# Hybrid attention and RWKV-7 layer on eight cores: gathers split between two engines, and projection panels moved into the levels of a triangular inverse

### What does this kernel compute?

```python
h = rms_norm(x, pre_mix_g); proj = h @ w_in
q, k, v, (rr, kr, vr, wd, ad, gd), gates = split(proj)       # z = z + (z_prev - z) * rwkv_shift for the six
gates = sigmoid(gates + gate_bias)
y_attn = sink_window_attention(q, k, v, sinks, rel_bias)     # window of 2 chunks of 64 frames
# RWKV-7: 16 heads of 64, for each frame
s_kk = einsum('bhij,bhj->bhi', S, -kk_t)
S = S * w_t + s_kk * (kk_t * a_t) + v_t * k_t                # outer products
y = einsum('bhij,bhj->bhi', S, r_t)
y_rwkv = (group_norm(y) + bonus) * (sigmoid(gd) @ w_gate_up)
merged = gates[0] * (y_attn @ w_branch[0]) + gates[1] * (y_rwkv @ w_branch[1])
x = x + rms_norm(merged @ w_out, post_mix_g)
x = x + rms_norm(square(relu(rms_norm(x, pre_ffn_g) @ w_ff_up)) @ w_ff_down, post_ffn_g)
```

### What was edited?

1. Of the twelve gathers of diagonal blocks (1,024, 768 and 256 elements in 32 partitions), GpSimd takes the four of the first half of the heads and half of those of the second half; ScalarE keeps the other four.
2. The transposed token factors of score blocks 4 to 7 are no longer made between the scores: TensorE makes them between the panels of the second r job, and ScalarE evicts them after its gathers.
3. ScalarE copies the transposed inverse (XS) and makes the masked copies ahead of the gates; it evicts GA and applies gate A after that, between levels.
4. GB leaves its place ahead of the levels: its panels are cut into halves between levels from slot 0, and BA follows from slot 15. The first level waits for half of the masked copies only.
5. XS and stmp change their places in memory, the `once` buffers are used once, and one free room of the later panels waits for one panel more.
6. Slab 5 is rounded and split a step earlier, and in the state loop the decay product is made after both additions of a chunk.

```diff
@@ -150,11 +150,11 @@
     RA = [at_kib(f"RA{C}", [16, P], 136 + 8 * C if C < 3 else 58) for C in range(4)]
     UL = [(at_kib(f"UL{2 * C}", [16, CH], 10 + 4 * C), at_kib(f"UL{2 * C + 1}", [16, CH], 26 + 4 * C))
           for C in range(4)]
-    XS = at_kib("XS", [2, NBLK, BLK, BLK], 106)
+    XS = at_kib("XS", [2, NBLK, BLK, BLK], 102)
     m_own0, m_own = at_kib("m_own0", [2 * NBLK], 207.5), at_kib("m_own", [NBLK], 207.5625)
     Tt = at_kib("Tt", [4, 528], 42)
     diag = at_kib("diag", [2, 4, 8, 32], 26)
-    stmp = at_kib("stmp", [D], 114)
+    stmp = at_kib("stmp", [D], 192)
     Q16 = [at_kib(f"Q16_{i}", [16, CH], 102 + 8 * i) for i in range(2)]
     Q32 = [at_kib(f"Q32_{i}", [16, CH // 2], 114 + 2 * i) for i in range(2)]
     SV = [at_kib(f"SV{i}", [16, HD], 106 + 4 * i) for i in range(2)]
@@ -178,7 +178,7 @@
-    rooms = [(136, "ul_mm", 4), (144, "ul_mm", 4), (42, "ul_mm", 4), (168, "panel_mm", 2), (160, "panel_mm", 4),
+    rooms = [(136, "ul_mm", 4), (144, "ul_mm", 4), (42, "ul_mm", 4), (168, "panel_mm", 3), (160, "panel_mm", 4),
              (50, "ul_mm", 8), (58, "ul_mm", 8), (70, "bk_mm", 4), (78, "bk_mm", 8), (118, "v_mm", 8), (86, "bk_mm", 12),
              (94, "bk_mm", 14), (126, "v_mm", 16), (102, "y_mm", 2), (110, "y_mm", 2), (152, "y_mm", 2), (176, "y_mm", 2)]
     tail = [at_kib(f"panel{k}", [2 * D], k) for k, _, _ in rooms]
...
@@ -284,8 +284,7 @@
     n_parts = [2 if k >= 4 else 1 for _, k, _ in units]
     job_slots = 2 * KC - 1
     unit_slot = [sum(n_parts[:u]) for u in range(len(units) + 1)]
-    BA_AT = 11
-    assert unit_slot[-1] - unit_slot[BA_AT] >= job_slots
+    assert unit_slot[-1] >= job_slots * (BB_J - GB_J)
     AT_TR, AT_O, RB_AT, BON_AT, G_AT = (5, 6), 8, (10, 13), 16, (18, 20)
     BK_AT = (4, 7, 9, 12, 14, 15, 17)
...
@@ -438,11 +434,25 @@
             pool.wait_ge(S("kb"), m + 1)
             TT(kpo[:, m, :], tmp["kS"][:, OWN:T], tmp["ka"][:, OWN:T], ALU.mult).then_inc(S("kpo"), 1)
-        pool.wait_ge(S("atok_mm"), 8)
+        def gather(n, hh, g, c0, c1):
+            rows, s0 = slice(32 * g, 32 * g + 32), 32 * (g % 2)
+            nc.gpsimd.tensor_copy(diag[rows, hh, c0:c1], Asc[rows, c0:c1, 8 * hh:8 * hh + 8, s0:s0 + 32]) \
+                .then_inc(S("diag_pool"), 1)
+            pool.wait_ge(S("diag_pool"), n + 1)
+
+        pool.wait_ge(S("asc_ev"), 4)
+        pool.wait_ge(S("kpo"), KC)
+        for g in range(4):
+            gather(g, 0, g, 0, 4)
+        pool.wait_ge(S("atok_mm"), 4)
         ms(XS[:, 0].rearrange("p a b c -> p (a b c)"), 0.0).then_inc(S("xs_init"), 1)
         pool.wait_ge(S("xs_init"), 1)
         ms(XS[:, 0].rearrange("p a b c -> p a (b c)")[:, :, 0:BLK * BLK:BLK + 1], 1.0).then_inc(S("xs_init"), 1)
-
+        pool.wait_ge(S("xs_init"), 2)
+        for n, c0, c1, done in ((4, 0, 3, 7), (6, 3, 4, 8)):
+            pool.wait_ge(S("asc_ev"), done)
+            for g in range(2, 4):
+                gather(n + g - 2, 1, g, c0, c1)
         mixes = 0
         for i in range(2):
@@ -467,6 +477,7 @@
             mixes += 1
         pool.wait_ge(S("x_back"), 4)
+        pool.wait_ge(S("atok_mm"), 8)
         for s in range(2):
             ms(Q16[s][:].rearrange("p a b -> p (a b)"), 0.0).then_inc(S("xs_init"), 1)
         pool.wait_ge(S("r_done"), 2)
@@ -650,6 +661,13 @@
         spread_norms(4)
+        def factor_tokens(i):
+            hh, C = head_half[i]
+            after(pe, "at_ev", i)
+            for mm_ in range(4):
+                r = tr(bank(4)[:, P * mm_:P * mm_ + P], atl[:, 4 * hh + mm_, P * C:P * C + P], ident[:])
+            r.then_inc(S("atok_mm"), 1)
+
         for i, (hh, C) in enumerate(head_half):
             if i >= 2:
                 pe.wait_ge(S("asc_ev"), i - 1)
@@ -676,20 +694,20 @@
                                atl[64 * e:64 * e + 64, m, P * C + CH * o:P * C + CH * o + CH],
                                bk[64 * e:64 * e + 64, 2 * C + o, m, :], start=True, stop=True)
             r.then_inc(S("sc_mm"), 1)
-            after(pe, "at_ev", i)
             if i == 0:
                 pe.wait_ge(S("ss"), 2)
-            for mm_ in range(4):
-                r = tr(bank(4)[:, P * mm_:P * mm_ + P], atl[:, 4 * hh + mm_, P * C:P * C + P], ident[:])
-            r.then_inc(S("atok_mm"), 1)
+            if i < 4:
+                factor_tokens(i)
             if i == 2:
                 spread_norms(6)
         def piece(i):
-            j, i = BA_J, i - unit_slot[BA_AT]
-            if not 0 <= i < job_slots:
+            j, i = GB_J + i // job_slots, i % job_slots
+            if j == BB_J:
                 return
+            if i == 1:
+                combine(j - 1)
             if i == 0:
                 panel_mm(first_panel[j])
             else:
@@ -719,7 +737,9 @@
                     piece(unit_slot[u] + x // part)
         combine(Q_J)
-        run(R_J + 1, last=False)
+        for i in range(4):
+            factor_tokens(4 + i)
+            panel_mm(first_panel[R_J + 1] + i)
         pe.wait_ge(S("q_ev"), 1)
         pe.wait_ge(S("sc_ev"), 8)
         pe.wait_ge(S("asc_ev"), 8)
@@ -733,7 +753,7 @@
         combine(R_J)
         panel_mm(first_panel[GD_J])
         combine(R_J + 1)
-        run(GA_J, GB_J, behind=GD_J, last=False)
+        run(GA_J, behind=GD_J, last=False)
         def attention(u):
@@ -782,16 +802,17 @@
                 r.then_inc(S("rb_mm"), 1)
         for u, (pair, k, s) in enumerate(units):
-            if u == 1:
-                combine(GB_J)
             if k < 5:
                 if k == 0:
                     after(pe, ("ul_ev", "ul_ev_late")[s], 4 * pair)
                     if u == 0:
+                        pe.wait_ge(S("xt_ev"), 5)
+                        pe.wait_ge(S("x_back"), 4)
+                        pe.wait_ge(S("at_soft"), 2)
                         pe.wait_ge(S("x_ev"), 4)
+                    if u == 1:
                         pe.wait_ge(S("xt_ev"), 9)
-                        pe.wait_ge(S("at_soft"), 2)
                 else:
                     pe.wait_ge(S("lv_ev"), 16 * pair + (4 * (k - 1) + 2 * s + 2 if k < 4 else 13 + s))
@@ -1022,8 +1043,7 @@
             act.wait_ge(S("k_sh"), m + 1)
             after(act, "ss_mm", m // 4)
             A(sq[m % 4][:], tmp["kS"][:], ACT.Square, scale=col("k_k", m)).then_inc(S("sq"), 1)
-            if m > 0:
-                w_hi(4 + 2 * m)
+            w_hi(4 + 2 * m if m > 0 else 5)
             if m + 1 < KC:
                 factors(m + 1)
             if m == KC - 1:
@@ -1032,7 +1052,8 @@
                 head_roots(1)
             act.wait_ge(S("nv"), m + 2)
             A(vb[:, :, m, :], nv[:].rearrange("p (c t) -> p c t", c=NCH), ACT.Copy, scale=col(OM_V, m)).then_inc(S("v_sc"), 1)
-            w_hi(5 + 2 * m)
+            if m > 0:
+                w_hi(5 + 2 * m)
             if m == 2:
                 act.wait_ge(S("kv_mm"), 1)
                 A(ktok[:], bank(6)[:, 0:P].rearrange("p (g d) -> p g d", g=2).unsqueeze(2).to_broadcast([P, 2, 2, HD]), ACT.Copy).then_inc(S("kv_ev"), 1)
@@ -1050,31 +1071,35 @@
         evict(R_J)
-        def gather(hh, g, c0, c1):
+        def gather(g, c0, c1):
             rows, s0 = slice(32 * g, 32 * g + 32), 32 * (g % 2)
-            A(diag[rows, hh, c0:c1], Asc[rows, c0:c1, 8 * hh:8 * hh + 8, s0:s0 + 32], ACT.Copy).then_inc(S("diag"), 1)
+            A(diag[rows, 1, c0:c1], Asc[rows, c0:c1, 8:16, s0:s0 + 32], ACT.Copy).then_inc(S("diag"), 1)
+
+        def factors_out(i):
+            hh, C = head_half[i]
+            act.wait_ge(S("atok_mm"), i + 1)
+            A(RA[C][:, 8 * hh:8 * hh + 8, 0:CH].rearrange("p (e m) j -> p e m j", e=2),
+              bank(4).rearrange("p (m e j) -> p e m j", m=4, e=2), ACT.Copy).then_inc(S("at_ev"), 1)
         act.wait_ge(S("slab_mm"), NSLAB)
         for i, (hh, C) in enumerate(head_half):
             act.wait_ge(S("sc_ev"), i + 1)
             A(Asc[:, C, 8 * hh:8 * hh + 8, :], bank(2 * (i % 2), 2).rearrange("p (h n s) -> p h n s", h=8, n=2)[:, :, 0, :],
               ACT.Copy).then_inc(S("asc_ev"), 1)
-            act.wait_ge(S("atok_mm"), i + 1)
             if i == 0:
                 act.wait_ge(S("v_sh"), KC)
-            A(RA[C][:, 8 * hh:8 * hh + 8, 0:CH].rearrange("p (e m) j -> p e m j", e=2),
-              bank(4).rearrange("p (m e j) -> p e m j", m=4, e=2), ACT.Copy).then_inc(S("at_ev"), 1)
-            if 4 <= i < 6:
-                for g in range(2):
-                    gather(0, 2 * (i - 4) + g, 0, 4)
+            if i < 4:
+                factors_out(i)
             if i == 6:
                 act.wait_ge(S("asc_ev"), 7)
-                for g in range(4):
-                    gather(1, g, 0, 3)
+                for g in range(2):
+                    gather(g, 0, 3)
         act.wait_ge(S("asc_ev"), 8)
-        for g in range(4):
-            gather(1, g, 3, 4)
+        for g in range(2):
+            gather(g, 3, 4)
+        for i in range(4, 8):
+            factors_out(i)
         act.wait_ge(S("bias_in"), 32)
```

(39 more changed lines are left out.)

### What does the profiler show before the change?

The page is one execution under the profiler, slowest core; times in us unless marked ns, Lnnn a source line. Parts: engine busy times, 40 slices in busy tenths (PEclk is TensorE's granted clock), DMA queues, the critical chain, the costliest instruction groups (busy, mean ns, idle before and its releaser), DMA issues.

```text
span 435.2 us, 9489 instructions; the slowest of 8 cores (426.9 to 435.2 us)
## 1 busy us (share of the span) xinstructions
PE 356.3 (82%) x4074; PEld 219.2 (50%) x4074; DVE 230.9 (53%) x389; ACT 177.3 (41%) x312; POOL 35.1 (8%) x85
## 2 busy tenths in 40 slices
PE   0799999999999968958567877977776875999993
PEld 0575777676665453712357643666665332333331
DVE  1957796568752744994497583255667125000003
ACT  2957886498624369113624102345554011111001
POOL 7101111101010001411300000000000000000000
PEclk9999999999999999987696998689999895999997
DMA  7984530926315863369301339466564999999950
GB/s 182 264 237 82 91 98 11 299 77 193 97 51 164 222 209 105 92 192 299 137 5 64 101 102 299 166 198 220 159 182 140 312 324 367 337 330 333 336 219 24
DMA packets 42698, 79.65 MB, mean 183 GB/s; under 512 B 3424, under 2 KB 25344, under 8 KB 42656
## 3 DMA queue, kind: packets, MB, share of 16 engines
q1 hardware_dynamic: 38688, 76.26, 55.8%
q10 hardware_dynamic: 3968, 2.79, 3.3%
HBM read 77.69 MB, written 1.05 MB: 181 GB/s over the span
## 4 chain that ended last, share of the span: by engine, by line
PE 66%; DVE 14%; ACT 7%; issue 7%; DMA 4%; ACTq 1%; DVEq 0%; SPq 0%
PE PS L526 23%; PE PS L490 20%; PE PS L714 3%; PE PS L814 3%; DVE SV L1555 2%; DMA once<-w_in 2%; PE PS L523 2%; DMA xs<-xT 2%; PE PS L617 1%; PE PS L842 1%; PE PS L544 1%; PE PS L838 1%; DVE wS L1539 1%; PE PS L541 1%; PE PS L869 1%
## 5 line engine op out<-in xcount | busy, mean ns | idle before, releaser
L490 PE MATMUL PS<-r1h,whi 128*128 128x512 f32 x136 | 56.3, 414 | 14.6 <-DVE wlo L1282 14.5
L490 PE MATMUL PS<-r1l,whi 128*128 128x512 f32 x136 | 54.1, 397 | 0.0
L490 PE MATMUL PS<-r1h,wlo 128*128 128x512 f32 x136 | 54.0, 397 | 0.0
L938 ACT ACTIVATE ytmp<-PS 128x512 f32<-128x512 f32 (+2 forms) x14 | 8.1, 576 | 90.2 <-PE PS L526 78.8
L490 PEld LDWEIGHTS PS<-r1h,whi 128*128 128x128 f32 x136 | 26.2, 193 | 28.5 <-DVE wlo L1282 13.6
L526 PE MATMUL PS<-panel,hf 128*64 128x512 f32 x128 | 31.0, 641 | 1.7 <-issue 1.7
L490 PEld LDWEIGHTS PS<-r1h,wlo 128*128 128x128 f32 x136 | 26.2, 193 | 5.8
L490 PEld LDWEIGHTS PS<-r1l,whi 128*128 128x128 f32 x136 | 26.3, 193 | 5.4 <-issue 0.2
L526 PE MATMUL PS<-panel,f 128*64 128x512 f32 x128 | 27.9, 593 | 0.0
L1282 DVE TENSOR_TENSOR wlo<-raw,whi 128x1024 fp32r<-128x1024 f32 x17 | 20.7, 1216 | 4.4 <-ACT whi L931 4.3
L931 ACT ACTIVATE whi<-raw 128x1024 fp32r<-128x1024 f32 x17 | 17.8, 1047 | 10.9 <-DMA raw<-w_in 10.9
(11 more groups left out here) (248 smaller groups left out, 667.3 us busy)
## 6 DMA issues: line engine op xcount, KB each, us to landing
panel<-w_up SPq DMA_DIRECT2D x16, 1024.0 KB, 12.4
panel<-w_down SPq DMA_DIRECT2D x16, 1024.0 KB, 17.6
ring<-w_in SPq DMA_DIRECT2D x26, 512.0 KB, 6.0
raw<-w_in SPq DMA_DIRECT2D x16, 512.0 KB, 6.5
ring<-w_br SPq DMA_DIRECT2D x8, 512.0 KB, 4.7
panel<-w_br SPq DMA_DIRECT2D x4, 1024.0 KB, 9.4
panel<-w_out SPq DMA_DIRECT2D x4, 1024.0 KB, 7.0
once<-w_in SPq DMA_DIRECT2D x6, 512.0 KB, 9.3
```

What stands on the lines that cost most here:

```text
L490: r = mm(bank(bank_), w[n % 3][:, kc, :], x[:, kc, :], start=(kc == 0 and k == 0), stop=(kc == KC - 1 and k == 2))
L938: A(ytmp[j % 2][0:k, 0:ncol], acc_of(j)[0:k, 0:ncol], ACT.Copy).then_inc(S("job_ev"), 1)
```

### What were the times without the change?

| | us |
|---|---|
| median of three runs | 437.65 (437.43 to 446.25) |
| profiled execution, its own time | 436.93 |
| span of its slowest core (core 7) | 435.2 |
| spans of the eight cores | 426.9 to 435.2 |
| busy in the span: TensorE / VectorE / ScalarE / GpSimd | 356.3 / 230.9 / 177.3 / 35.1 |
| scores | 145.9 to 163.6 |
| substitution on VectorE | 173.5 to 193.9 |
| levels and UL of the first pair | 212.9 to 244.0 |
| levels and UL of the second pair | 244.0 to 286.3 |

### What happened to the run time?

New time over old: 0.9644, so faster.

| | before | after |
|---|---|---|
| median of six runs, us | 444.56 (437.43 to 469.14) | 429.56 (420.17 to 432.58) |
| profiled execution, its own time | 436.93 | 420.17 |
| span of its slowest core | 435.2 | 418.4 |

The ratio of after to before is 0.9644, 95% interval 0.9608 to 0.968. Some executions of either kernel had a die at a lower clock for part of the time; they raise both medians and the ratio leaves them out. Taken from the two fastest executions before (437.43 and 437.65 us), the ratio is worth 15.6 us, which puts the changed kernel at about 422 us; the gain is about twice the 8 us that the sum had forecast.

A forecast was written before the change was run, and what follows sets the result against it. One dependent chain was taken to set the order from the scores to the first level. Shorter entry -14, panels in the levels +10, state loop -3.5 and slab rounding -0.5 gave -8: 429.5 us, range 423.5 to 435.5.

The forecast's parts named there:

- the sum: Whole kernel: -14 for gathers and entry, +10 for panels in the levels, -3.5 state loop, -0.5 slab rounding, together -8 us.
- a time within 2% of the old one: Whole kernel: chance 0.52, against 0.45 for faster by over 2% and 0.03 for slower by over 2%.
- The gathers: Scores to substitution: sharing gathers with GpSimd and moving late factors ends the substitution 3 to 7 us earlier.
- slab 5: Slab rounding done earlier: worth at most 0.9 us, entered in the sum as 0.5.
- The entry to the levels: Substitution end to level 0: without gate and job 10 us remain, a gain of 9; with the gathers 12 to 16.
- What the panels cost in the first pair: First stretch of levels: added panel halves partly hide, as VectorE is busy 18.69 of 22 us; cost 5 to 8 us.
- The step that failed: the second pair: Second pair of levels: panel halves in all 31 slots, 11 formerly free, and two combines more cost 3 to 4 us.
- The state loop: State loop: the 0.69 us decay product, put behind both additions, leaves the path in about five chunks, saving 3.4 us.
- The tail: End of the kernel: moves as it is, with no gain or cost of its own.
- The way it might have been slower: GpSimd copies of 3 us delay the second transpose and low-clock panels stretch the levels by 16 us, ending at 443 us.

### Why was the prediction right, and where its sum fell short?

**The main cause.** The chain from the scores to the first level of the inverse is shorter: level 0 starts 15.9 us earlier (210.7 to 194.8, medians of the cores). The first pair of levels, filled with the second gate job's panels, gives 7.0 of that back, so it is done 8.8 us earlier. Two parts that each lie on that chain bring most of it. With all gathers back on ScalarE the second transpose started 5.1 us and level 0 6.5 us later, and the kernel was 6.1 us slower; with the first gate put back ahead of the transposed copy level 0 started 5.7 us later and the median core span was 6.4 us longer (by the ratio 4.2 us slower, with two intervals that just overlap). The third big share is the state loop: with the decay product put back between the two additions the loop took 3.4 us more. The last is the second pair of levels, 2.4 us shorter, against the forecast.

**The direction and the mechanism** were right: no engine had much less to do (TensorE was busy 356.3 us before and 352.4 after, ScalarE 177.3 and 171.0), and the gain came from what stood in line on ScalarE ahead of dependent work. The size was not: about 8 us were forecast and 15.6 measured, and a time within 2% of the old one had been called slightly likelier than a faster one. That the median of all executions, 429.56 us, falls on the forecast 429.5 is luck; the ratio puts the changed kernel at about 422 us, below the range of 423.5 to 435.5.

**The gathers.** Forecast was an earlier substitution by 3 to 7 us, for the gathers and the late factors together, if a GpSimd copy of 1,024 elements took 1.1 to 2 us. It took 1.03, as ScalarE's did (1.05), and the second transpose came 7.7 us earlier: 5.1 of that are the gathers, 0.6 is an earlier start of the scores (145.1 to 144.5, of at most 0.9 forecast for slab 5), and 2.1 are left, by difference, for the factors moved behind the scores, for which the forecast had no price of its own. The substitution ended 8.6 us earlier, as it also took 0.9 us less (22.4 to 21.5).

**The entry to the levels.** 12 to 16 us were forecast together with the gathers, 15.9 were measured, but two errors cancel in that. The substitution came 8.6 us earlier, more than the 3 to 7 forecast. What remains behind it, counted as 10 us, is what the trace shows (184.7 to 194.8), but the forecast took it off the 19 us of the slowest core; the median core had 17.4 us there, so the gain was 7.3 us and not 9.

**What the panels cost in the first pair.** 5 to 8 us were forecast, 7.0 measured (31.1 to 38.0 us). The reason, that VectorE sets the pace and part of the panels hides, was only half right. In the levels proper, where VectorE set the pace before (busy 18.7 us of 21.7), the stretch grew by 2.0 us (21.7 to 23.7). The rest is in the two UL units behind (9.4 to 14.2), where TensorE sets the pace: its busy time grew from 7.2 to 10.9 us, at a granted clock of 0.76 in place of 1.00, and its pauses from 2.0 to 3.2 us. Moving the job paid little by itself: with its panels back ahead of the levels level 0 came 8.4 us later and the first pair was 6.5 us shorter, and the kernel took 1.1 us more, which the intervals don't separate from nothing. So the move was not what brought the gain. It does take the panels out of the way of the entry: with them ahead, TensorE of core 0 reached level 0 nine microseconds after the masked copies were done.

**The step that failed: the second pair.** 3 to 4 us more were forecast for it; the pair took 2.4 us less (40.6 to 38.3). Two things were wrong. First, the slots: the forecast had all 31 filled where 11 had been free, and two combines more. The code has 32 slots, of which 15 were filled before and 30 after (the 11 is the unit at which BA started, slot 14), and nearly all the added panels are in the first pair. In the second pair the trace has 13 panel halves before and 14 after (52 and 56 matmuls of 128x256), and two combines before and three after. One half (0.65 to 1.12 us) and one combine (0.66 to 1.11) make 1.3 to 2.2 us, not 3 to 4. Second, the step took the rest of the stretch as fixed, and it is not. TensorE was busy as long as before (31.9 and 31.8 us) although it had the more to do, as the granted clock of the stretch went from 0.87 to 0.91, and its pauses without anything that the views show it waiting for fell from 8.8 to 5.9 us a core. Those pauses are waits of TensorE for its own instructions (the last section has the packets), and they go with weight loads: with the first five late panels held back until the levels were done they fell to 2.5 us and the pair took 32.3 us. Why the changed kernel meets fewer of them wasn't tried and stays open; its panels land at other points of the instruction stream. This step is 6 us of the 7 that the sum of 8 fell short of the 14.9 us of the medians; 2 more are the entry, which had been put at 14, less 0.6 for the state loop and 0.5 for the first pair.

**The state loop.** 3.4 us were forecast for five chunks of 0.69; a chunk went from 5.76 to 5.04 us, the loop from 50.5 to 47.6 (2.9 us), and with the product put back it took 3.4 us more.

**The tail** moved as it was: 98.0 us before and after from the first yB to the end, with the DMA engines busy for 90% or more of most of it.

**The way it might have been slower** (GpSimd copies of 3 us, and panels that stretch the levels by 16 us) met neither condition: 1.03 us and 7.0 us.

The trace agrees with what the Trainium skill says on its page "SBUF — State Buffer", section "Who interferes with whom": a VectorE instruction with at most one input in SBUF, outside the modes that use both ports, does not get in the way of GpSimd. VectorE's transpose took 1.98 us while GpSimd copied and 1.95 without. It agrees on the other side too, two inputs of VectorE against GpSimd's reads. GpSimd's instructions of 128x256 that work on r took 0.61 us where no two-input product of the substitution ran beside them, and 1.82 us where such products ran for 1.35 us of their time; all six of them in a core took 5.4 us before and 8.2 in the changed kernel, where they fell beside the later, longer products.

### What carries over to other kernels?

When an engine hands a dependent chain one short copy, look at what stands in its instruction order ahead of that copy: a gate of 1.75 us cost 5.7 us here, since it brought its own wait for another engine with it. Work that fills a stretch (panels between levels) is nearly free where another engine sets the pace and costs its full time where its own does, so price each stretch by itself. Count the slots and the work of each stretch from the trace and not from a constant of the code. And where TensorE pauses with nothing to wait for, look at the loads in flight and at the packets of its instruction queue before counting the stretch as fixed.

### What was not expected of the hardware?

- **TensorE pauses for its instructions, longer beside weight loads.** In the second pair each core lost 8.8 us before, 5.9 after, 2.5 with five 1 MB panels held back, and 7.5 with 640 KB loaded there in addition. The trace shows the DMA engines close to full in such a pause: 0.8 to 1.0 busy in nearly every slice from 221 to 224.6 us, with branch panels and the low-rank gate's weights in flight. The Trainium skill, page "Runtime: NRT & Kernel Launch", section "Instruction fetch mechanics", says that the sequencer fetches its instructions through a DMA queue of its own in blocks of 16 KiB and that the cost of a block boundary is "mostly hidden". The page of the profile lists 32 packets of an instruction queue, 0.52 MB, about one for every 256 of TensorE's 8,204 instructions. Their times in the trace show that here the cost is not hidden. In core 0 after, the packet before the pause of 3.73 us (222.08 to 225.81) started at 215.48, and the next only at 223.47; it landed at 224.55, and TensorE went on 1.26 us later. From 221 to 226 us the queues were (packets, MB, share of the 16 engines):

```profile
q1 hardware_dynamic: 285, 1.04, 61.6%
q10 hardware_dynamic: 118, 0.35, 19.6%
q8 instruction: 1, 0.02, 1.3%
```

  Every one of the 61 pauses over 1 us in the levels and UL units of both kernels, in all cores, ended 1.11 to 1.68 us after such a packet had landed, while these packets come 4.5 us apart. So the pauses are waits for instructions. Loads are not their only cause: in core 0 before, one of 1.78 us stood at 246.8 with the DMA engines idle. That a packet is late because it queues behind the loads is the reading that the two runs with moved loads suggest; it is not shown packet by packet.
- **A long pause can cost more than its length.** In core 0 after, the granted clock was 1.00 from 214 us to 224.6, within the pause of 3.73 us, and 0.50, the lower of its two levels (1.2 GHz), in the 4.2 us behind the pause; panel halves took 1.12 us behind it and 0.65 ahead of it. With the five panels held back, and so with fewer pauses, the second pair had a clock of 1.00 in place of 0.91. Not every pause did this: behind one of 2.70 us at 275.7 in core 5 before the clock stayed at 1.00, and why it fell in the one case and not in the other is open.
- **GpSimd copies 32x1024 float32, strided, as fast as ScalarE:** 1.03 against 1.05 us, 0.82 against 0.84 us for 768 elements.
